# A routed expert stage in blocks of 32 rows on four column quarters of TensorE, with the rows gathered two blocks ahead and one output store a block

### Which function is being tuned?

```python
def grouped_experts(xf, expert, gate, w_gate, w_up, w_down):
    ...
    def run(args):
        xb, e = args
        hdn = jax.nn.silu(xb @ w_gate[e]) * (xb @ w_up[e])
        return hdn @ w_down[e]
    yr = lax.map(run, (xr, blk_e)).reshape(cap, D)
    contrib = (yr.astype(jnp.float32) * row_w[:, None]).astype(xf.dtype)
    return jnp.zeros_like(xf).at[row_tok].add(contrib)
```

### What was edited?

A block has 32 rows instead of 64, and there may be 161 blocks instead of 98. TensorE runs four column quarters, each with the same 32 rows and a quarter of the output columns: gate/up streams 128 + 128 columns in each quarter for each of 8 steps, down 256 columns for each of 4 steps, and one transpose turns the hidden block instead of two. One indirect transfer gathers a block. It goes into one of two halves of `xg`, two blocks ahead; VectorE copies the half into `xa`, which frees it for the next gather, and turns `xa` later. The output goes out in one store of 128 KB, from 128 partitions in pieces of 1 KB. The one-hot tables of the router have 161 instead of 98 columns, and part of them shares memory with an older table.

```diff
--- before.py
+++ after.py
@@ -39,8 +39,8 @@
 EPS = 1e-6
 NEG = -1.0e30
 LOW = -1.0e37
-BR = 64
-MAXBLK = 98
+BR = 32
+MAXBLK = 161
 SHIFT = BR.bit_length() - 1
 GROUP = 4
 GW = GROUP * P
@@ -2641,13 +2641,19 @@
         rank = a.sb("rank", [P, NT, 2])
         cnt, nb, incl, base, zero32 = (a.sb(n, [P, NEXP]) for n in ("cnt", "nb", "incl", "base", "zero32"))
         cnti = a.sb("cnti", [P, NEXP], I32)
-        big = a.sb("big", [P, NT * 2, NEXP])
+        OWN = 27
+        spare = a.sb("spare", [P, (2 * NT - OWN) * MAXBLK])
+        big = spare[:, 0:2 * NT * NEXP].rearrange("p (i e) -> p i e", e=NEXP)
         slotf = a.sb("slotf", [P, NT * 2])
         ranki, lowf = a.sb("ranki", [P, NT * 2], I32), a.sb("lowf", [P, NT * 2])
         rowio, blkio = a.sb("rowio", [P, BR]), a.sb("blkio", [P, MAXBLK])
         onerow = a.sb("onerow", [P, NT * 2, BR])
         blki, blkf = a.sb("blki", [P, NT * 2], I32), a.sb("blkf", [P, NT * 2])
-        oneblk = a.sb("oneblk", [P, NT * 2, MAXBLK])
+        ownblk = a.sb("ownblk", [P, OWN, MAXBLK])
+
+        def oneblk(r, i):
+            return ownblk[r, i, :] if i < OWN else spare[r, (i - OWN) * MAXBLK:(i - OWN + 1) * MAXBLK]
+
         tp = a.ps("tp")
         po = [[a.ps(f"po{m}{n}") for n in range(2)] for m in range(2)]
         pl, pr = a.ps("pl"), a.ps("pr")
...
@@ -2904,12 +2910,11 @@
                 v.tensor_tensor(onerow[:, sl, :], bc(rowio[:].unsqueeze(1), [P, q, BR]), bc(lowf[:, sl].unsqueeze(2), [P, q, BR]), ALU.is_equal)
                 for i in range(q * c, q * c + q):
                     r = slice(0, rows_of(i // 2))
-                    v.tensor_scalar(oneblk[r, i, :], blkio[r, :], blkf[r, i:i + 1], keep["tok"][r, i // 2:i // 2 + 1], ALU.is_equal, ALU.mult).then_inc(sm["oh_ok"], 1)
-            v.memset(keep["rows"][:, :, MAXBLK:MAXBLK + 1], 0)
+                    v.tensor_scalar(oneblk(r, i), blkio[r, :], blkf[r, i:i + 1], keep["tok"][r, i // 2:i // 2 + 1], ALU.is_equal, ALU.mult).then_inc(sm["oh_ok"], 1)
+            v.memset(keep["rows"][:, MAXBLK:MAXBLK + 3], 0)
             v.wait_ge(sm["map_ok"], 1)
             for q in range(4):
-                for hh in range(2):
-                    v.tensor_scalar(keep["rows"][32 * q:32 * q + 32, hh, 0:MAXBLK], pl[32 * hh:32 * hh + 32, 0:MAXBLK], 4.0, float(q), ALU.mult, ALU.add)
+                v.tensor_scalar(keep["rows"][32 * q:32 * q + 32, 0:MAXBLK], pl[0:BR, 0:MAXBLK], 4.0, float(q), ALU.mult, ALU.add)
             v.drain()
 
         @block.tensor
...
@@ -2984,16 +2989,18 @@
         wd = [keep["ew_d"], a.sb("wd", [P, DE // P, D])]
         rows = keep["rows"]
         cur = a.sb("cur", [P, 2], I32)
-        xg = a.sb("xg", [P, 2, D // 4])
-        xT = a.sb("xT", [P, KD, 2, 32])
-        sg = a.sb("sg", [P, DE // 2])
-        hid = a.sb("hid", [P, DE // 2])
-        hT = a.sb("hT", [P, 2, 2, BR])
-        y = a.sb("y", [P, D // 2])
+        xg = a.sb("xg", [P, 2 * (D // 4)])
+        xa = a.sb("xa", [P, D // 4])
+        xT = a.sb("xT", [P, KD, BR])
+        sg = a.sb("sg", [P, P])
+        hid = a.sb("hid", [P, P])
+        hT = a.sb("hT", [P, 4, BR])
+        y = a.sb("y", [P, D // 4])
         zero = a.sb("zero", [BR, D])
         pgu, ph, py = a.ps("pgu"), a.ps("ph"), a.ps("py")
-        names = ("xg_in", "xt_ok", "gu_ok", "sg_ok", "hid_ok", "h_t", "h_ok", "y_ok", "y_cp", "y_st", "zero_ok", "tail_st", "go")
+        names = ("xg_free", "xt_ok", "gu_ok", "sg_ok", "hid_ok", "h_t", "h_ok", "y_ok", "y_cp", "y_st", "zero_ok", "tail_st", "go")
         sm = {n: a.sem(n) for n in names}
+        xg_in = [a.sem(f"xg_in{i}") for i in range(2)]
         gu_in, d_in = [keep["ew_gu_in"], a.sem("gu_in")], [keep["ew_d_in"], a.sem("d_in")]
         block = a.block()
         quarters = io["xn2"].rearrange("r (q c) -> (r q) c", q=4)
@@ -3018,10 +3025,10 @@
             for e in range(1, NEXP):
                 if e >= 2:
                     lo = sp.value_load(keep["blocks"][0:1, e - 1:e], min_val=1, max_val=MAXBLK)
-                    sp.wait_ge(sm["gu_ok"], lo * 2)
+                    sp.wait_ge(sm["gu_ok"], lo)
                 load_gate_up(sp, io, wgu[e % 2], e, gu_in[e % 2])
                 if e >= 2:
-                    sp.wait_ge(sm["y_ok"], lo * 2)
+                    sp.wait_ge(sm["y_ok"], lo)
                 load_down(sp, io, wd[e % 2], e, d_in[e % 2])
 
             n = sp.value_load(keep["blocks"][0:1, NEXP:NEXP + 1], min_val=1, max_val=MAXBLK)
@@ -3037,30 +3044,33 @@
         def _(pool):
             pool.memset(zero[:], 0.0).then_inc(sm["zero_ok"], 1)
             n = pool.value_load(keep["blocks"][0:1, NEXP:NEXP + 1], min_val=1, max_val=MAXBLK)
-            with pool.Fori(0, n + 1) as b:
-                pool.wait_ge(sm["xt_ok"], b + 1)
-                pool.tensor_copy(cur[:], rows[:, :, ds(b, 1)].squeeze(2))
-                pool.drain()
-                for hh in range(2):
-                    pool.indirect_dma_start(xg[:, hh, :], None, quarters, bass.IndirectOffsetOnAxis(ap=cur[:, hh:hh + 1], axis=0)).then_inc(sm["xg_in"], 16)
+            pool.sem_inc(sm["xg_free"], 2)
+            with pool.Fori(0, (n + 3) >> 1) as g:
+                for half in range(2):
+                    pool.wait_ge(sm["xg_free"], 2 * g + half + 1)
+                    pool.tensor_copy(cur[:, half:half + 1], rows[:, ds(2 * g + half, 1)])
+                    pool.drain()
+                    pool.indirect_dma_start(xg[:, D // 4 * half:D // 4 * half + D // 4], None, quarters,
+                                            bass.IndirectOffsetOnAxis(ap=cur[:, half:half + 1], axis=0)).then_inc(xg_in[half], 16)
+            pool.wait_ge(xg_in[0], 16 * ((n + 3) >> 1))
+            pool.wait_ge(xg_in[1], 16 * ((n + 3) >> 1))
 
         @block.scalar
         def _(s):
-            s.sem_inc(sm["y_st"], 32)
+            s.sem_inc(sm["y_st"], 16)
 
             def gate(b):
-                s.wait_ge(sm["gu_ok"], 2 * b + 2)
-                s.activation(sg[:], pgu[:, 0:DE // 2], ACT.Silu).then_inc(sm["sg_ok"], 1)
+                s.wait_ge(sm["gu_ok"], b + 1)
+                s.activation(sg[:], pgu[:, 0:P], ACT.Silu).then_inc(sm["sg_ok"], 1)
 
             def turned_hidden(b):
                 s.wait_ge(sm["h_t"], b + 1)
-                s.activation(hT[:], ph[:, 0:2 * P].rearrange("p (k h t) -> p k h t", k=2, h=2), ACT.Copy).then_inc(sm["h_ok"], 1)
+                s.activation(hT[:], ph[:, 0:P].rearrange("p (k t) -> p k t", k=4), ACT.Copy).then_inc(sm["h_ok"], 1)
 
             def store(b):
                 row = s.snap(b * BR)
                 s.wait_ge(sm["y_cp"], b + 2)
-                for half in range(2):
-                    s.dma_start(io["yslot"][ds(row, BR), 512 * half:512 * half + 512], y[BR * half:BR * half + BR, :]).then_inc(sm["y_st"], 16)
+                s.dma_start(io["yslot"][ds(row, BR), :].rearrange("r (t c) -> t r c", t=4), y[:]).then_inc(sm["y_st"], 16)
 
             def first(b, par, j, begins):
                 gate(b)
@@ -3076,38 +3086,51 @@
             over_blocks(s, first, rest)
             n = s.value_load(keep["blocks"][0:1, NEXP:NEXP + 1], min_val=1, max_val=MAXBLK)
             store(n - 1)
-            s.wait_ge(sm["y_st"], n * 32 + 32)
+            s.wait_ge(sm["y_st"], n * 16 + 16)
             s.sem_inc(sm["go"], 1)
 
         @block.vector
         def _(v):
             v.sem_inc(sm["y_cp"], 1)
-            v.sem_inc(sm["xt_ok"], 1)
-
-            def turn_rows(b):
-                v.wait_ge(sm["xg_in"], 32 * b + 32)
-                v.transpose(xT[:].rearrange("p k h t -> p h k t"), xg[:].rearrange("p h (k t) -> p h k t", t=32)).then_inc(sm["xt_ok"], 1)
+
+            def rows_in(b):
+                v.wait_ge(xg_in[0], 16 * ((b + 2) >> 1))
+                v.wait_ge(xg_in[1], 16 * ((b + 1) >> 1))
+                v.tensor_copy(xa[:], xg[:, ds((b & 1) * (D // 4), D // 4)]).then_inc(sm["xg_free"], 1)
+                v.drain()
+
+            def turn_rows():
+                v.transpose(xT[:], xa[:].rearrange("p (k t) -> p k t", t=32)).then_inc(sm["xt_ok"], 1)
+                v.drain()
 
             def hidden(b):
                 v.wait_ge(sm["sg_ok"], b + 1)
-                v.tensor_tensor(hid[:], sg[:], pgu[:, DE // 2:DE], ALU.mult).then_inc(sm["hid_ok"], 1)
-                turn_rows(b + 1)
+                v.tensor_tensor(hid[:], sg[:], pgu[:, P:2 * P], ALU.mult).then_inc(sm["hid_ok"], 1)
+                turn_rows()
 
             def rows_done(b):
-                v.wait_ge(sm["y_ok"], 2 * b + 2)
-                v.wait_ge(sm["y_st"], 32 * b + 32)
-                v.tensor_copy(y[:], py[:]).then_inc(sm["y_cp"], 1)
+                v.wait_ge(sm["y_ok"], b + 1)
+                v.wait_ge(sm["y_st"], 16 * b + 16)
+                v.tensor_copy(y[:], py[:, 0:D // 4]).then_inc(sm["y_cp"], 1)
 
             def first(b, par, j, begins):
                 hidden(b)
                 if not begins:
                     rows_done(b - 1)
+                rows_in(b + 2)
 
```

(43 more changed lines are left out.)

### Where does the old version spend its time?

One profiled execution on the slowest core, in us unless ns is written; L12 is line 12 of the kernel. 1 busy time (PEld: TensorE's weight loads), 2 busy tenths in 40 slices (PEclk: granted clock), 3 DMA queues, 4 the chain that ended last, 5 costly groups with the idle time before them and its releaser, 6 DMA issues. The chain is left out here.

```text
span 3316.8 us, 43110 instructions
## 1 busy us (share of the span) xinstructions
PE 2759.5 (83%) x14178; PEld 1349.1 (41%) x14179; DVE 1629.8 (49%) x3740; ACT 1036.4 (31%) x1887; POOL 813.4 (25%) x940
## 2 busy tenths in 40 slices
PE   7999998895976566777995779995999999999960
PEld 3545444352543234554664544442333333333320
DVE  1137377685876688888883424444111111111117
ACT  1123264464335469874663310110000000000002
POOL 1403122032541233323333300000211211211226
PEclk9999999997878788988998989997999999999985
DMA  6010101011332211100005835542887768877758
GB/s 210 27 52 20 67 13 36 34 35 42 113 107 75 65 32 45 37 26 14 20 14 167 258 115 195 179 140 99 294 306 263 244 247 297 284 278 265 261 184 337
DMA packets 239488, 456.08 MB, mean 138 GB/s; under 512 B 39212, under 2 KB 92958, under 8 KB 239342
## 3 DMA queue, kind: packets, MB, share of 16 engines
q1 hardware_dynamic: 195838, 334.50, 29.3%
q0 software_dynamic: 27872, 89.48, 8.7%
q10 hardware_dynamic: 15632, 30.29, 2.4%
HBM read 368.53 MB, written 85.65 MB: 137 GB/s over the span
## 5 line engine op out<-in xcount | busy, mean ns | idle before, releaser
L779 PE MATMUL pj_cm<-pj_xT,pj_w 128*64 128x512 f32 (+1 forms) x1216 | 396.4, 600 | 5.7 <-ACT pj_xst L677 3.2
L3093 DVE TENSOR_TENSOR ex_hid<-ex_sg,ex_pgu 128x256 f32<-128x256 f32 x83 | 34.9, 421 | 586.4 <-ACT ex_sg L3053 586.4
L3122 PE MATMUL ex_pgu<-pre_down_wgu,ex_xT 128*64 128x512 f32 x1312 | 293.0, 599 | 13.6 <-DVE ex_xT L3089 13.6
L3122 PE MATMUL ex_pgu<-ex_wgu,ex_xT 128*64 128x512 f32 x1344 | 297.7, 595 | 0.4 <-issue 0.4
L779 PEld LDWEIGHTS pj_cm<-pj_xT,pj_w 128*64 128x64 f32 (+1 forms) x1216 | 153.8, 164 | 240.7 <-issue 231.4
L2267 PE MATMUL ap_SB<-keep_kT,ap_qs 64*128 64x512 f32 (+3 forms) x640 | 164.7, 619 | 51.9 <-DVE ap_m L2193 43.2
L2279 PE MATMUL ap_TB<-keep_const,ap_L 128*128 128x128 f32 x1088 | 168.9, 298 | 45.0 <-ACT ap_PT L2015 42.1
L2015 ACT ACTIVATE ap_PT<-ap_TB 128x512 f32<-128x512 f32 (+3 forms) x320 | 154.6, 529 | 148.3 <-PE ap_TB L2279 147.0
L2290 PE MATMUL ap_OB<-ap_PT,keep_V 128*64 128x128 f32 x2176 | 152.6, 300 | 46.2 <-ACT ap_PT L2015 46.2
L3045 POOL DMA_INDIRECT ex_xg<-xn,ex_cur x168 | 161.0, 958 | 104.2 <-issue 104.2
L2279 PEld LDWEIGHTS ap_TB<-keep_const,ap_L 128*128 128x128 f32 x1088 | 125.5, 149 | 149.5 <-issue 59.0
(11 more groups left out here) (552 smaller groups left out, 4630.8 us busy)
## 6 DMA issues: line engine op xcount, KB each, us to landing
pre_down_wgu<-in_w_gate SPq DMA_DIRECT2D x16, 2048.0 KB, 9.4
pre_down_wgu<-in_w_up SPq DMA_DIRECT2D x16, 2048.0 KB, 14.9
pre_down_wd<-in_w_down SPq DMA_DIRECT2D x16, 2048.0 KB, 9.2
ex_wgu<-in_w_gate SPq DMA_DIRECT2D x16, 2048.0 KB, 9.0
ex_wgu<-in_w_up SPq DMA_DIRECT2D x16, 2048.0 KB, 14.8
ex_wd<-in_w_down SPq DMA_DIRECT2D x16, 2048.0 KB, 9.6
yslot<-ex_y ACTq DMA_DIRECT2D x166, 128.0 KB, 6.5
pj_x<-in_x_prompt SPq DMA_DIRECT2D x16, 512.0 KB, 5.2
```

The source lines that it names most:

```text
L779: mm = pe.matmul(cm[u % 2][cols * n:cols * n + cols, 0:width_], w[:, k, c0:c0 + cols], xT[:, k, 0:width_], start=(k == 0), stop=(k == KD - 1))
L3122: mm = pe.matmul(pgu[BR * t:BR * t + BR, :], xT[:, k, :, :], wgu[par][:, k, :, 256 * t:256 * t + 256], start=(k == 0), stop=(k == KD - 1))
```

### How fast was the old version?

| | |
|---|---|
| time, median of three | 3319.18 us (3318.74 to 3327.46) |
| profiled execution | 3318.59 us, its span 3316.8 us |
| TensorE busy over the span | 2759.5 us (83%) |
| blocks in the expert stage | 83 (ex_hid x83) |
| expert stage | first gate/up matmul at 2303.4 us, last at 3198.1 us |
| in 2400 to 3000 us | TensorE 600.0 us busy, VectorE 96.1, ScalarE 42.5, GpSimd 117.4; granted clock 1.00; DMA share 0.74 to 0.83 |

### What did the forecast say?

The prediction took the round trip of the single y buffer under weight load to bound blocks, no longer TensorE: -90 + 112 + 3 = +25 us, less some for stores at a load's edge, gives 3335 us, range 3245 to 3390.

### Faster or slower?

Run time went up by 5.2%.

The changed kernel takes 3496.93 us (3490.18 to 3497.50) against 3319.99 us of the kernel before on the same chips: ratio 1.0523, 95% interval 1.0503 to 1.0544, 177 us more.

A forecast was written before the change was run, and what follows sets the result against it.

The forecast's parts named there:

- the landing time: Output store in the expert stage: lands 7.1 us after issue while expert weights load, 2.7 us when they do not.
- The loop copy, issue, landing: Round trip on the one y buffer in the expert stage: 7.5 us under load, no longer hidden under a 5.5 us block.
- The term: Expert stage, store wait on one y buffer: 5.4 us more per expert, less 1.9 us slack, 3.5 x 32 = 112 us.
- 1.9 us of slack: Expert stage: about 1.9 us per expert before the down projection waits, taken off the store's 5.4 us.
- The mechanism: Expert stage, one y buffer: VectorE's copy waits for the last store, hidden under 10.82 us, not under 5.5.
- TensorE's gain: Expert stage: column quarters overlap four ways, a block takes 5.5 us, 147 blocks 808 us, 90 us less than before.
- The gather: Gather of a block's rows in the expert stage: has two blocks' time now and costs nothing.
- The 3 us for the wider tables: Wider one-hot tables ahead of the expert stage: add about 3 us.
- The other side: Expert-stage store lands in under 5 us under load, loop fits under TensorE's block, 3240 us; faster by over 0.3%: 0.38.

### Why the prediction had the direction and missed the size

The prediction said slower, 3335 us (3245 to 3390): TensorE gains 90 us, the single output buffer costs 112 us, and 3 us more go ahead of the stage. The kernel took 3497 us, against 3320 us before.

**Main cause.** The new store is written with the four column quarters as its outermost dimension, so 4 of 16 DMA engines carry the whole 128 KB (4 signal packets a store beside 128 pieces). While expert weights load, it then lands 9.6 us after issue instead of the 7.1 us of the two stores before: in one store of each kind, followed by its packets, 4.3 us before the first piece and 5.0 us for the pieces, where the store on 16 engines (below) has 3.9 and 1.9 us. Until it has landed the next block's output can't be copied into the single buffer; the next turned hidden block (`hT`) comes from ScalarE only after that copy and the issue of its store, and TensorE waits for it. Written over 128 pieces, and so on 16 engines, with the same bytes, piece size and buffer (but into other places of the output array), the kernel took 3272 us, 225 us less and 1.4% faster than before; with four stores that write the same pieces to the same addresses, each on 16 engines, 3340 us. With the 4-part store kept and the weight loads cut to almost nothing it took 3264 us. Both halves are needed: few engines, and load on them. Of the 225 us, 156 us come back with the pieces at their old addresses; whether the other 68 us are ScalarE's longer issue of four stores or the places of the pieces is open.

**The step that failed: the landing time.** The prediction took 7.1 us under load from the old stores, which had 64 rows as outermost dimension, for a store whose pattern begins with a dimension of 4; what it measured is 9.6 us. That pattern stands in the diff, and the count of engines could be read from it with the rule of the Trainium skill ("DMA: Bandwidth & Descriptors", section "Why a DMA increments its semaphore by 16 and not by 1"); the trace agrees, with 132.6 packets a store of which 128 are data, where the 16-engine form has 144. The loop copy, issue, landing was reckoned at 7.5 us (its four parts, 0.36, 0.2, 7.1 and 0.1, make 7.76) and is 10.2 us in the timeline.

**Its price.** The term was 112 us, from 20 us of load per expert and 1.9 us of slack. With 10.2 us in place of 7.5 the same sum gives an estimate of ((20 / 10.2) x 4.7 - 1.9) x 32 = 234 us. Against the kernel with hardly any weight traffic (stage of 849.5 us) the changed one has 1070.6 us: 221 us, twice the forecast. Of it 159 us are TensorE's waits for the turned hidden block, 50 us are slower matmuls, which the prediction had not reckoned with at all, and 12 us were not traced further. Busy time of the gate/up and down matmuls is 873 us against 823 us in the run without weight traffic, and the granted clock goes with it. A long wait in the changed kernel, and its stretches (us, busy times, then PEclk, DMA share, GB/s), the first while TensorE waits for `hT` until 2827.7 us, its 0.22 us of work being the end of the group before, the second behind it:

```profile
2827.71 3.42 PE L3158 MATMUL ex_py<-ex_wd,ex_hT 128*32 128x256 f32 x32 [3.49 <-ACT ex_hT L3068]
...
2824.00:2827.50 3.50, 0.22 (x6) 0.00 (x0) 0.72 (x2) 0.12 (x1) 0.18 (x1) 1.00 0.12 47
...
2828.00:2831.00 3.00, 3.00 (x32) 1.17 (x24) 0.64 (x2) 0.00 (x0) 0.97 (x1) 0.50 0.31 87
```

After 3.49 us of waiting the granted clock is 0.50 from 2828 to 2831 us, the lower of its two levels (1.2 GHz), and the down matmuls take 3.42 us instead of 1.92. Over 2400 to 3100 us the mean is 0.94, against 1.00 before.

**The mechanism was right, its size was not.** The single buffer, hidden under a block of 10.82 us, is not hidden under 5.58 us; ScalarE, which issues the store ahead of `hT`, hands the delay to TensorE. With the four stores, where copies are 7.3 us apart under load, the kernel takes 3340 us, close to the forecast of 3335 with its 7.5 us. That closeness is partly luck: the loss by the store is 72 us there (921.4 less 849.5) and not 112, and TensorE's gain is 45 us and not 90, so two errors of 40 and 45 us nearly cancel. The gather cost nothing, as said: in the changed kernel VectorE waits for gathered rows only at the start (18 us in all, up to 2316 us). The 3 us for the wider tables can't be seen: the stage begins at 2304.1 us against 2303.4 before, and at 2299.2 to 2308.0 us in the runs with another store or without weights, which do the same work ahead of it.

**TensorE's gain was half of what was said.** The four quarters do overlap: 64 gate/up records take 3.66 us, a block 5.58 us against the 5.5 us predicted, that is 147 x 0.08 = 12 us. Left out was the switch between experts, where TensorE waited for nothing that the profile shows: mostly 0.66 us and 1.13 us in turn, some 28 us over 31 switches, almost nothing before (0.4 us in all). Why it costs this now stays open. The stage's floor, from the run with hardly any weight traffic, is 849.5 us, 45 us less than the 894.7 before, and not 90.

**The other side.** Its strongest form was that the store lands in under 5 us under load and 3240 us result. The single store on 16 engines lands 6.1 us after issue under load, with copies 6.1 to 6.7 us apart, and that already costs almost nothing: 3.8 us of waits for `hT`, and a stage of 854 us (2307.9 to 3161.9 us) against the floor of 849.5. The quick turns between two loads and the slack of a block take it up. So the limit of 5 us was stricter than needed, and the time was 3272 us, not 3240, because the gain on TensorE was smaller.

### What carries over to other kernels?

When a store or load is rewritten, count the DMA engines that its pattern gives it: read the outermost dimension of both sides, and check it in the profile by packets per DMA (data pieces, plus one signal for each engine that took part; on ScalarE's queue this held for all four forms here, 80, 132.6, 144 and 48). The count doesn't tell on GpSimd's queue: the same 4-part stores issued from there have about 144 packets each (18012 packets for 94 stores and 94 gathers of 48). When a block is made shorter, put each round trip that it used to hide (buffer copied, stored, landed) against the new length, with the landing time under load and for the new shape. In an engine's program, work that others wait for should not stand behind a wait that it does not need: here `hT` stood behind the store.

### What did the runs show that was not expected?

- A 128 KB store on 4 engines is harmless on a quiet chip (copies never waited longer than 0.9 us, and not for it) and costs 221 us of 1070.6 us beside weight loads of 2 MB each.
- Beside weight loads a 128 KB store first waits: its first piece moved 4.3 us after issue on 4 engines and 3.9 us on 16, and 1.2 us after it without weight loads (one store of each). Nearly all that 16 engines gain lies in the part behind that, 1.9 us instead of 5.0.
- The ways to write the same 128 KB differ in ScalarE's issue time as well: 555 ns for the 4-part store, 343 ns for the one of 128 pieces, 1.77 us for four stores.
- After a wait of TensorE of 3.5 us its granted clock fell to 0.50 for the 3 us behind it. In the stage the matmuls were 50 us longer in sum than in the run without such waits, where the clock was 1.00 from 2400 to 3100 us.
